# Second attention: both output gates' products inside its sixteen turns

**Profile.** How to read it: one execution, slowest core, us unless ns; L and a number is a source line. 1 busy time by engine, 2 the same in 40 slices (tenths; PEclk the granted TensorE clock), 3 DMA queues, 4 the chain that set the end, 5 groups by cost and what they waited for, 6 DMA issues and landing times.

```text
span 897.9 us, 13410 instructions
## 1 busy us (share of the span) xinstructions
PE 811.9 (90%) x5491; PEld 642.5 (72%) x5491; DVE 485.1 (54%) x799; ACT 381.3 (42%) x643; POOL 48.4 (5%) x114
## 2 busy tenths in 40 slices
PE   6989999997877676879999998999999999999995
PEld 5977879764444332449989885558888999999974
DVE  6786648411110030064936585776666666666675
ACT  5564558310000100065456845655444544444454
POOL 5000030101010001000000000000000000000000
PEclk9998999999897888899999998999999999999998
DMA  9951154899999999996418554127555555555101
GB/s 281 376 194 47 48 217 182 346 380 423 420 420 422 420 421 421 411 344 210 141 63 313 189 197 142 48 97 255 165 166 177 188 188 187 189 186 195 49 1 47
DMA packets 76974, 205.81 MB, mean 229 GB/s; under 512 B 5720, under 2 KB 48896, under 8 KB 64624
## 3 DMA queue, kind: packets, MB, share of 16 engines
q1 hardware_dynamic: 68430, 150.44, 47.2%
q0 software_dynamic: 8480, 54.49, 15.0%
q10 hardware_dynamic: 2, 0.00, 0.0%
HBM read 203.87 MB, written 1.05 MB: 228 GB/s over the span
## 4 chain that ended last, share of the span: by engine, by line
PE 71%; DMA 16%; DVE 6%; ACT 4%; issue 2%; SPq 0%; POOL 0%; ACTq 0%; DVEq 0%
DMA big<-in_w_up 13%; PE ps L2049 10%; PE ps L2050 10%; PE ps L2051 9%; PE ps L1843 9%; PE ps L1845 8%; PE ps L1844 8%; PE ps L2162 5%; DMA big<-in_w_down 3%; PE ps L2141 1%; PE ps L2176 1%; DVE WL L1133 1%; PE ps L2396 1%; ACT WH L648 1%; PE ps L2333 1%
## 5 line engine op out<-in xcount | busy, mean ns | idle before, releaser
L1133 DVE TENSOR_TENSOR WL<-big,WH 128x1024 fp32r<-128x1024 f32 x154 | 186.6, 1222 | 105.9 <-ACT WH L648 105.0
L648 ACT ACTIVATE WH<-big 128x1024 fp32r<-128x1024 f32 x154 | 160.5, 1054 | 70.5 <-PE ps L2051 70.0
L1843 PE MATMUL ps<-XH,WH 128*128 128x256 f32 (+1 forms) x640 | 187.6, 293 | 2.1 <-DVE XL L1198 0.9
L1845 PE MATMUL ps<-XH,WL 128*128 128x256 f32 (+1 forms) x640 | 183.3, 286 | 0.0
L1844 PE MATMUL ps<-XL,WH 128*128 128x256 f32 (+1 forms) x640 | 183.3, 286 | 0.0
L1843 PEld LDWEIGHTS ps<-XH,WH 128*128 128x128 f32 x640 | 123.9, 194 | 7.8 <-issue 5.0
L1844 PEld LDWEIGHTS ps<-XL,WH 128*128 128x128 f32 x640 | 124.0, 194 | 0.8
L1845 PEld LDWEIGHTS ps<-XH,WL 128*128 128x128 f32 x640 | 123.8, 193 | 0.0
L2162 PE MATMUL ps<-big 128*32 128x256 f32 x1024 | 77.6, 470 | 40.8 <-DMA big<-in_w_gate 25.2
L2049 PE MATMUL ps<-WH,XH 128*128 128x512 f32 x240 | 98.0, 408 | 1.8 <-ACT big L986 1.0
L2162 PEld LDWEIGHTS ps<-big 128*32 128x32 f32 x1024 | 42.5, 134 | 76.9 <-issue 66.3
(11 more groups left out here) (397 smaller groups left out, 1085.2 us busy)
## 6 DMA issues: line engine op xcount, KB each, us to landing
big<-in_w_in SPq DMA_DIRECT2D x35, 1024.0 KB, 9.4
big<-in_w_gate SPq DMA_DIRECT2D x16, 1024.0 KB, 14.6
big<-in_w_up SPq DMA_DIRECT2D x16, 1024.0 KB, 15.0
big<-in_w_gate POOLq DMA_DIRECT2D x16, 1024.0 KB, 18.7
big<-in_w_up POOLq DMA_DIRECT2D x16, 1024.0 KB, 19.2
big<-in_w_down SPq DMA_DIRECT2D x16, 1024.0 KB, 15.4
big<-in_w_down POOLq DMA_DIRECT2D x16, 1024.0 KB, 19.4
big<-in_w_mlp_up SPq DMA_DIRECT2D x16, 1024.0 KB, 5.4
```

What stands on the lines that cost most here:

```text
L648: s.activation(dst, src, ACT.Copy).then_inc(ev("unit_high"), 1)
L1133: v.tensor_tensor(dst, src, h.bitcast(F32), ALU.subtract).then_inc(ev("unit_split"), 1)
L1843: mm(o, h, rh, start=first, stop=False, skip_group_check=skip)
L1845: return mm(o, l, rh, start=False, stop=last, skip_group_check=skip)
```

**Starting point.**

| what | value |
|---|---|
| time, median of 3 runs | 899.44 us (898.21 to 900.03) |
| the profiled execution | 899.61 us, span 897.9 us |
| TensorE matmul busy | 811.9 us, 90% of the span |
| VectorE busy | 485.1 us, 54% |
| ScalarE busy | 381.3 us, 42% |
| share of the chain that ended last | TensorE 71%, DMA 16%, VectorE 6%, ScalarE 4% |
| attention, from its first scores to its last product with v | 545.2 to 604.2 us |

**Task.**

```python
proj = h @ w_in[l]                                   # 1024 -> 7 x 1024
u_x, u_g, q, k, v, g_lru, g_att = jnp.split(proj, split_idx, axis=-1)
c = causal_depthwise_conv(u_x, conv_w[l], conv_b[l])
y_lru = rg_lru(c, ...) * jax.nn.gelu(u_g)
y_att = stick_breaking_attention(to_heads(q), to_heads(k), to_heads(v))
merged = jax.nn.sigmoid(g_lru) * (y_lru @ w_br_lru[l]) + jax.nn.sigmoid(g_att) * (y_att @ w_br_att[l])
x = x + merged @ w_out[l]
```

**Change tried.** The separate stage of the 8 g_lru units goes. Both gates are now loaded as column halves (4 units for each half of 512 columns, 16 units in all), and turn n of the attention multiplies the whole unit n+1: four row products a turn in place of two, through banks 6 and 7. Unit 0 stands around the first two scores. So ScalarE and VectorE prepare one unit a turn in place of one every second turn. In ScalarE's odd turns `high2` now stands between the copy of the transposed weights and `take_values`. The recurrence's pieces are moved to lower unit numbers, so that they end with k = 39 in place of k = 43, and the copies of v stand behind that loop. The last turn takes the first two row products of the next stage (`lru_rows`) as filling.

```diff
 SLABS2 = (...
-          + [("row", "w_in_2", s, c * D) for c in (4, 5) for s in range(4)]
-          + [("half", "w_in_2", s, 6 * D + 512 * n) for n in range(2) for s in range(2)]
+          + [("row", "w_in_2", s, 4 * D) for s in range(4)]
+          + [("half", "w_in_2", s, 5 * D + 512 * n) for n in range(4) for s in range(2)]
...
 # ScalarE
-            for k in range(48):
+            for k in range(U_GLRU):
                 high2(k + 3)
...
+            act.wait_ge(ev("unit_used"), U1 + U_V + DC)
+            s.activation(halves(vtok2[:, 0, :]), ps[:, 0:2, :], ACT.Copy).then_inc(ev("v_ready"), 1)
+            high2(U_GLRU + 3)
             act.wait_ge(ev("lru_done"), 4)
...
-            def gate_of_att(n):
-                act.wait_ge(ev("unit_used"), U1 + U_GATT + 4 * (n + 1))
-                for t in range(TT):
-                    s.activation(gate_halves[:, t, n, :], ps[:, 6 + t, :], ACT.Sigmoid).then_inc(ev("g_att_ready"), 1)
+            def open_gate(g, t):
+
+                act.wait_ge(*((ev("unit_used"), U1 + U_GLRU + 4 * (g + 1)) if t else (ev("gate_summed"), g + 1)))
+                dst = g_lru[:, t, g * 512:(g + 1) * 512] if g < 2 else gate_halves[:, t, g - 2, :]
+                s.activation(dst, ps[:, 6 + t, :], ACT.Sigmoid)\
+                    .then_inc(ev("g_lru_ready" if g < 2 else "g_att_ready"), 1)
 
             sigmoids(0)
-            for t in range(TT):
-                gate_of_lru(t)
             for n in range(HEADS2):
-                if n == 8:
-                    gate_of_att(0)
                 if n + 1 < HEADS2:
                     sigmoids(n + 1)
+                if n % 4 == 3:
+                    open_gate(n // 4, 1)
                 keys = (n % TT + 1) * P
                 act.wait_ge(ev("att_turned"), n + 1)
                 if n >= 2:
                     act.wait_ge(ev("y_att"), n - 1)
                 s.activation(attT(n % 2)[:, 0:2 * keys], ps[:, 5, 0:2 * keys], ACT.Copy)\
                     .then_inc(ev("attT_ready"), 1)
-                if n % 2 == 0:
-                    high2(U_GATT + 3 + n // 2)
-                    if n >= 10:
-                        for c in (n - 10, n - 9):
-                            high_in_place(zg, c, U_GATT + n // 2)
-                elif n > 1:
+                if n % 4 == 2:
+                    open_gate(n // 4, 0)
+                if n < HEADS2 - 1:
+                    high2(U_GLRU + 4 + n)
+                if n >= 12:
+                    for c in (2 * (n - 12), 2 * (n - 12) + 1):
+                        high_in_place(zg, c, U_GLRU + n + 1)
+                if n % 2 and n > 1:
                     take_values(n // 2 - 1)
...
 # VectorE, in turn n
-                if n % 2:
-                    low2(U_GATT + 3 + n // 2)
...
+                low2(U_GLRU + 3 + n)
...
 # TensorE
-            for c in range(DC):
-                token_unit(U_GLRU + c, c, 0, xh2, xl2, 4, c == 0, c == DC - 1)
-                used_after(token_unit(U_GLRU + c, c, 1, xh2, xl2, 4, c == 0, c == DC - 1))
...
+            gate_rows(0, 0, 0)
+            gate_rows(0, 0, 1)
             pe.wait_ge(ev("v_ready"), TT)
             z_scores(0)
             z_scores(1)
+            gate_rows(0, 1, 0)
+            gate_rows(0, 1, 1)
             for n in range(HEADS2):
                 j, qt = divmod(n, TT)
                 nk = qt + 1
                 if n + 2 < HEADS2:
                     z_scores(n + 2)
-                if n == 0:
-                    pe.wait_ge(ev("g_lru_ready"), TT)
-                    gate_rows(n, 0)
+                if n + 1 < HEADS2:
+                    gate_rows(n + 1, 0, 0)
+                else:
+                    lru_rows(0, 0)
                 pe.wait_ge(ev("att_ready"), n + 1)
                 if n:
                     pe.wait_ge(ev("attT_ready"), n)
...
                 last.then_inc(ev("att_turned"), 1)
+                if n + 1 < HEADS2:
+                    gate_rows(n + 1, 0, 1)
+                else:
+                    lru_rows(1, 0)
                 if n:
-                    gate_rows(n, 0)
                     weigh_values(n - 1)
-                gate_rows(n, 1)
+                if n + 1 < HEADS2:
+                    gate_rows(n + 1, 1, 0)
+                    gate_rows(n + 1, 1, 1)
```

More of the change, by code:

```diff
@@ L956, in _ @@
                         .then_inc(ev("unit_taken_by_scalar"), 1)
-                if k == 42:
-                    act.wait_ge(ev("unit_used"), U1 + U_V + DC)
-                    s.activation(halves(vtok2[:, 0, :]), ps[:, 0:2, :], ACT.Copy).then_inc(ev("v_ready"), 1)
                 if k in (16, 17, 20, 21):
@@ L965, in _ @@
                             .then_inc(ev("gate_act"), 1)
-                if k in (27, 28):
-                    if k == 27:
+                if k in (24, 25):
+                    if k == 24:
                         act.wait_ge(ev("gated_input"), 4)
-                    s.activation(half_of(zc, k - 27), half_of(zx, k - 27), ACT.Tanh, scale=0.5)\
+                    s.activation(half_of(zc, k - 24), half_of(zx, k - 24), ACT.Tanh, scale=0.5)\
                         .then_inc(ev("tanh_done"), 1)
[L971 to L975, removed]
+                if k in (26, 27):
+                    act.wait_ge(ev("tanh_done"), k - 25)
+                    s.activation(half_of(zx, k - 26), half_of(zx, k - 26), ACT.Exp).then_inc(ev("a_ready"), 1)
+                if k in (28, 29):
+                    if k == 28:
                         act.wait_ge(ev("unit_taken_by_scalar"), TAKEN_S1 + 16)
-                    s.activation(half_of(zg, k - 31), half_of(zg, k - 31), ACT.Gelu_apprx_tanh)\
+                    s.activation(half_of(zg, k - 28), half_of(zg, k - 28), ACT.Gelu_apprx_tanh)\
                         .then_inc(ev("gelu_done"), 1)
-                if k in (33, 34):
-                    s.activation(half_of(zc, k - 33), half_of(zc, k - 33), ACT.Sqrt, scale=-1.0)\
+                if k in (30, 31):
+                    s.activation(half_of(zc, k - 30), half_of(zc, k - 30), ACT.Sqrt, scale=-1.0)\
                         .then_inc(ev("mult_ready"), 1)
+            act.wait_ge(ev("unit_used"), U1 + U_V + DC)
+            s.activation(halves(vtok2[:, 0, :]), ps[:, 0:2, :], ACT.Copy).then_inc(ev("v_ready"), 1)
+            high2(U_GLRU + 3)
             act.wait_ge(ev("lru_done"), 4)
[L984 to L987, removed]
             def sigmoids(n):
@@ L1023, in _ @@
                     .then_inc(ev("attT_ready"), 1)
-                if n % 2 == 0:
-                    high2(U_GATT + 3 + n // 2)
-                    if n >= 10:
-                        for c in (n - 10, n - 9):
-                            high_in_place(zg, c, U_GATT + n // 2)
-                elif n > 1:
+                if n % 4 == 2:
[6 more added lines that the diff above has]
+                if n % 2 and n > 1:
                     take_values(n // 2 - 1)
             take_values(DC - 1)
-            for c in (6, 7):
-                high_in_place(zg, c, U_BRL)
-            gate_of_att(1)
             high2(U_BRL + 3)
@@ L1630, in gated_output @@
                 v.tensor_tensor(two(zg, q), two(zg, q), two(zc, q), ALU.mult).then_inc(ev("lru_done"), 1)
-            for k in range(48):
+            for k in range(U_GLRU):
                 low2(k + 3)
-                if k == 42:
-                    dve.wait_ge(ev("unit_used"), U1 + U_V + DC)
-                    v.tensor_copy(halves(vtok2[:, 1, :]), ps[:, 2:4, :]).then_inc(ev("v_ready"), 1)
                 if 8 <= k < 16:
@@ L1648, in _ @@
                     ins.then_inc(ev("conv_ready"), 1)
-                if 22 <= k < 26:
-                    q = k - 22
+                for q in {22: (0, 1), 23: (2, 3)}.get(k, ()):
                     dve.wait_ge(ev("gate_act"), 2 * q + 2)
@@ L1655, in _ @@
                     v.tensor_tensor(two(zi, q), two(zi, q), two(zc, q), ALU.mult).then_inc(ev("gated_input"), 1)
-                if 30 <= k < 34:
-                    q = k - 30
+                if 27 <= k < 31:
+                    q = k - 27
                     dve.wait_ge(ev("a_ready"), 1 + q // 2)
@@ L1662, in _ @@
                                            op1=ALU.mult).then_inc(ev("one_plus_a"), 1)
-                if 35 <= k < 39:
-                    q = k - 35
+                for q in {32: (0, 1), 33: (2, 3)}.get(k, ()):
                     dve.wait_ge(ev("mult_ready"), 1 + q // 2)
@@ L1667, in _ @@
                     v.tensor_tensor(two(zi, q), two(zi, q), two(zc, q), ALU.mult).then_inc(ev("lru_input"), 1)
-                if 39 <= k < 43:
-                    if k == 39:
+                if 34 <= k < 38:
+                    if k == 34:
                         dve.wait_ge(ev("lru_input"), 4)
-                    for c in (2 * (k - 39), 2 * (k - 39) + 1):
+                    for c in (2 * (k - 34), 2 * (k - 34) + 1):
                         v.tensor_tensor_scan(out=zc[:, c, :], data0=zx[:, c, :], data1=zi[:, c, :], initial=0.0,
```

(43 more changed lines are left out.)

**Predicted.** The prediction took TensorE to bound this part, with only waits to win or lose. Matmul changes 2 us plus odd-turn waits 7 us minus the start's gain of 5 us gave +4 us: 903.5 us, range 897.5 to 908.5.

**After the run.** Run time stayed within half a per cent, up by 0.46%.

The changed kernel takes 902.65 us (median of 7 runs, 901.11 to 903.55), the kernel before 898.21 us (897.64 to 900.03, 7 runs). The ratio is 1.0046, 95% interval 1.0036 to 1.0056: slower by 4.4 us. The profiled execution of the changed kernel took 902.31 us with a span of 900.6 us, 2.7 us over the span of before. The profiled execution of the kernel before, 899.61 us, is one of its longer ones.

What follows compares the result with a forecast made beforehand.

Steps and rivals of the forecast that it cites:

- Moving the products is worth nothing by itself: g_lru stage and attention turns: TensorE bounds, so moving products does not make them cheaper; only waits can be won or lost.
- The start wins about 5 us: Start of attention: rows of units 0 and 1 fill TensorE's idle 3.2 of 20 us; gains about 5 us.
- The recurrence, compressed into fewer units: Before the attention's masks: recurrence expected to end at about 524, with first scores at about 525.
- The odd turns lose about 1 us each, 7 us in all: Turns 3 to 13: unit split between copy and emptying delays the v product about 1 us each; about 7 us.
- The late turns: Late odd turns: the splits of y_lru also stand between copy and emptying; included in the about 7 us.
- A pair of turns: Attention: two turns go from 6.58 us to about 10.7, where 9.3 would be even.
- the added changes between kinds of matmul: In the turns: the same matmuls cost about 2 us more than in the old stage of 96 matmuls.
- the forecast of +4 us: Whole kernel: 2 + 7 - 5 = +4 us, giving 903.5 us.
- the sign: Whole kernel: slower, chance 0.65; same 0.18, faster 0.17.
- the two main terms: Start of attention gains about 5 us; odd turns' waits for the bank lose about 7 us.
- The strongest way to the other side: Odd turns: if more row products hide the bank's emptying, the 7 us fall away; about 896 us.

**Why the prediction was right.**

**Main cause.** The change puts ScalarE's split of a weight unit (1.05 us), needed only turns later, in front of the emptying of the bank of values, for which TensorE waits in every odd turn of the attention from turn 3 on. In a usual one of these TensorE's wait grew from 0.35 to 1.29 us, in the seven odd turns together from 2.5 to 8.7 us. With only the emptying moved ahead of the unit split and of the splits of the recurrence's output in the late turns, the changed kernel took 893.13 us in place of 902.65; with only the split put ahead of the emptying in the kernel before, and no row moved, that took 904.28 in place of 898.3. The forecast was 903.5 us, the measured time 902.65, against 898.21 before.

**Moving the products is worth nothing by itself.** The forecast said that TensorE bounds this part, so that only waits can be won or lost. This held: with the bank emptied first, turns 2 to 13 took 36.7 us once the 66 moved matmuls are taken off at 0.227 us each, against 36.5 before.

**The start wins about 5 us.** The forecast was that the row products of the first gate unit fill TensorE's idle time at the start of the attention and keep its clock up. The traces give 4.8 us. Two waits of 2.2 and 1.0 us became one of 0.6, and the clock, 0.83 there before, stayed at 1.00. Where the bank was emptied first, taking the row products out of that gap again cost 2.8 us by the traces (896.03 us in place of 893.13 by medians). The other 2.0 us are not shown to have one cause, and a start of the kernel before with nearly the same waits took 0.7 us less in another execution, where the clock fell later. The recurrence, compressed into fewer units, ended at 524.1 where 524 was expected, in time for the scores at 525.3.

**The odd turns lose about 1 us each, 7 us in all.** The wait grew by 0.94 us in each of the usual turns, and by 6.2 us over all seven. The late turns were a little off: the splits of the recurrence's output lengthened the wait of turn 13 to 1.90 us as expected, but turn 15, which has no unit split, waited only 0.27 us. A pair of turns took 10.4 us where 10.7 was forecast, 6.58 before.

**Two terms were mis-sized, and nearly cancelled.** The forecast put the added changes between kinds of matmul, scores and transposes next to row products, at about 2 us, without a row for it. With the bank emptied first they are 0.16 us in a usual pair of turns, some 0.9 us over turns 2 to 13, and only 0.2 us of that is left in the sum of these turns. And the forecast had no term for the clock inside the turns: after the wait of 1.90 us in turn 13 TensorE fell to the lower level for some 3 us, which cost 1.6 us. With the splits of the recurrence's output moved behind the emptying that wait was 1.30 us, the clock stayed, and the kernel took 899.07 us. That the forecast of +4 us came within 1 us of the measured +4.4 is therefore luck in part; the sign and the two main terms are not. The strongest way to the other side, about 896 us if more row products hid the emptying, did not come about: only one row product stands between the transposes and the product that waits, before and after.

**What to carry to other kernels.**

An engine that is half idle can still hold up the one that bounds the kernel: ScalarE was busy 10 of 20 us in these turns, and the place of one instruction of 1.05 us in its order, behind or ahead of the emptying, made 6 of 900 us (899.07 against 893.13 us in the changed kernel, 898.3 against 904.28 in the one before). When work is added to a helper engine, list what it does between the event that frees it and the event that the bounding engine waits for, and put what is needed later behind both. The Trainium skill says in Perfetto Trace Analysis, section Optimizing Scalar/DVE Operations, that ScalarE and VectorE may cause bubbles on other engines without being saturated, and advises to break instructions up; the traces here agree on the first, and show that a changed order was enough.

**What the runs showed of the hardware.**

The clock went down after a few of the waits only. In the changed kernel waits of 1.29 us in each pair of turns left the granted clock at 1.00 from 540 to 580 us; after the one of 1.90 us it fell, and matmuls of 512 columns went from 0.23 to 0.42 us apart. With that wait at 1.30 us it did not fall. At the start of the attention it fell after a wait of 2.19 us with the gap unfilled, and not after one of 0.6 us. When it falls differs: after waits of 2.2 us at the same place, the kernel before had its first slow matmul as soon as it resumed (548.33), and the same kernel with only the unit split moved 3 us later (551.02). These are single profiled executions, and where between such waits the fall begins was not tried.
